# Norms at stage borders done in pairs of tiles, in one row buffer, without meetings

**Trace summary.** How to read it: one execution, slowest core, us unless ns; L and a number is a source line. 1 busy time by engine, 2 the same in 40 slices (tenths; PEclk the granted TensorE clock), 3 DMA queues, 4 the chain that set the end, 5 groups by cost and what they waited for, 6 DMA issues and landing times.

```text
span 3398.2 us, 48606 instructions
## 1 busy us (share of the span) xinstructions
PE 3100.0 (91%) x19880; PEld 2778.1 (82%) x19880; DVE 1564.4 (46%) x3110; ACT 1207.7 (36%) x2466; POOL 175.7 (5%) x138
## 2 busy tenths in 40 slices
PE   6999999979899988969999999999997899999997
PEld 6989999879677787967888898888886788977776
DVE  5555555444555536445546434322324444343333
ACT  3333333443455434334544323121222444332222
POOL 0000000000000020000000020202102000001111
PEclk9999999989899998979999999999998999999999
DMA  5222222222366642211111012121221100022332
GB/s 143 66 75 59 73 60 71 75 78 77 110 188 186 188 146 81 79 58 38 34 49 35 26 35 67 58 75 50 65 60 52 33 26 19 23 82 80 98 90 73
DMA packets 394284, 253.12 MB, mean 74 GB/s; under 512 B 22096, under 2 KB 379600, under 8 KB 394064
## 3 DMA queue, kind: packets, MB, share of 16 engines
q1 hardware_dynamic: 393424, 246.36, 24.7%
q0 software_dynamic: 640, 3.67, 0.3%
HBM read 247.89 MB, written 2.10 MB: 74 GB/s over the span
## 4 chain that ended last, share of the span: by engine, by line
PE 46%; DVE 6%; ACT 2%; issue 2%; DMA 0%; POOLq 0%; POOL 0%; DVEq 0%; SPq 0%; ACTq 0%
PE scores L391 5%; PE scores L393 5%; PE scores L392 5%; PE proj L391 5%; PE proj L393 5%; PE proj L392 5%; PE outp L1721 2%; PE outp L1995 2%; PE scores L1705 1%; PE proj L430 1%; PE tr L391 1%; PE tr L393 1%; PE tr L392 1%; PE outp L391 1%; PE outp L393 1%
## 5 line engine op out<-in xcount | busy, mean ns | idle before, releaser
L391 PE MATMUL proj<-slab_hi,hx_hi 128*128 128x384 f32 (+1 forms) x1640 | 568.4, 347 | 34.2 <-DVE slab_lo L356 17.6
L356 DVE TENSOR_TENSOR slab_lo<-raw,slab_hi 128x1536 fp32r<-128x1536 f32 (+2 forms) x272 | 424.4, 1574 | 346.9 <-ACT slab_hi L349 346.3
L393 PE MATMUL proj<-slab_hi,hx_lo 128*128 128x384 f32 (+1 forms) x1640 | 546.8, 333 | 0.0
L392 PE MATMUL proj<-slab_lo,hx_hi 128*128 128x384 f32 (+1 forms) x1640 | 546.4, 333 | 0.0
L349 ACT ACTIVATE slab_hi<-raw 128x1536 fp32r<-128x1536 f32 (+2 forms) x272 | 348.1, 1306 | 337.9 <-PE scores L393 130.6
L391 PEld LDWEIGHTS proj<-slab_hi,hx_hi 128*128 128x128 f32 x1640 | 316.2, 193 | 37.3 <-DVE slab_lo L356 18.6
L392 PEld LDWEIGHTS proj<-slab_lo,hx_hi 128*128 128x128 f32 x1640 | 316.5, 193 | 0.2
L393 PEld LDWEIGHTS proj<-slab_hi,hx_lo 128*128 128x128 f32 x1640 | 315.1, 192 | 0.0
L391 PE MATMUL proj<-hx_hi,slab_hi 128*128 128x512 f32 x480 | 198.3, 413 | 2.9 <-DVE hx_lo L456 1.8
L393 PE MATMUL proj<-hx_hi,slab_lo 128*128 128x512 f32 x480 | 189.4, 395 | 0.0
L392 PE MATMUL proj<-hx_lo,slab_hi 128*128 128x512 f32 x480 | 189.3, 394 | 0.0
(11 more groups left out here) (554 smaller groups left out, 6682.5 us busy)
## 6 DMA issues: line engine op xcount, KB each, us to landing
raw<-in_ada_w SPq DMA_DIRECT2D x96, 512.0 KB, 4.2
raw<-in_ffn_w SPq DMA_DIRECT2D x176, 256.0 KB, 3.4
raw<-in_w_in_a SPq DMA_DIRECT2D x146, 256.0 KB, 3.6
raw<-in_ffn_w SPq DMA_DIRECT2D x24, 768.0 KB, 5.7
raw<-in_w_in_b SPq DMA_DIRECT2D x50, 256.0 KB, 3.8
raw<-in_w_in_ab SPq DMA_DIRECT2D x48, 256.0 KB, 3.5
raw<-in_w_in_a SPq DMA_DIRECT2D x10, 768.0 KB, 4.6
raw<-in_w_in_b SPq DMA_DIRECT2D x10, 768.0 KB, 4.8
```

Source lines behind the costliest of these rows:

```text
L356: e.tensor_tensor(lo, src, hi.bitcast(F32), ALU.subtract).then_inc(*s_lo.up())
L391: e.matmul(dst, lh, rh, start=first, stop=False)
L392: e.matmul(dst, lh, rl, start=False, stop=False)
L393: return e.matmul(dst, ll, rh, start=False, stop=last)
```

**Old kernel.**

| what | value |
|---|---|
| PE busy, share of the span | 91% |
| DVE busy | 46% |
| ACT busy | 36% |
| mean granted TensorE clock | 0.967 |
| out projection 1 to gated mixer: end of the last product, start of the next | 857.7, 876.13 us |
| out projection 2 to the second block's first mixer | 1469.3, 1507.02 us |
| feed-forward 1 to the second mixer | 2601.3, 2637.67 us |
| end of the last product to the end of the span | 3381.0 to 3398.2 us |

**Computes.**

```python
def first_block(x, mem, ...):
    for l in range(2):
        h = rms_norm(x, norm_gain[l])
        cols = h @ (w_in_a if l == 0 else w_in_b)
        mix = dilated_mixer(cols, ...) if l == 0 else hgrn2_mixer(cols, ...)
        mem_out = memory_cross_attention(q_mem, mem, ...)
        y = jnp.concatenate([mix, mem_out], axis=-1) * jax.nn.silu(gate)
        x = x + y @ w_out
    return x

def second_block(x, c, ctx, c_ctx, ...):
    for layer in range(2):
        h_x = modulate(rmsnorm(x, norm_g[layer, 0]), mod_x[0], mod_x[1])
        h_c = modulate(rmsnorm(ctx, norm_g[layer, 0]), mod_c[0], mod_c[1])
        o_x, o_c = mixer_ab(h_x, h_c, ...) if layer == 0 else mixer_c(h_x, h_c, ...)
        x = x + mod_x[2] * o_x
        h_x = modulate(rmsnorm(x, norm_g[layer, 1]), mod_x[3], mod_x[4])
        x = x + mod_x[5] * swiglu(h_x, ...)
        if layer == 0:          # the context (256 rows) takes the same way
            ...
    return rmsnorm(x, final_g)

def modulate(h, shift, scale):
    return h * (1 + scale) + shift
```

**Patch.** One buffer `y` of six row tiles serves as mixed rows, memory rows, scaled rows and output rows. The norm of the stage behind is made in the stage ahead, two tiles at a time: in the out projections the context's norm is spread over products 2 to 7, the first pair of x tiles is squared behind products 12 and 13 and turned behind product 14. The second pair is turned at the end (gated mixer) or after the first two tiles of the following mixer. The feed-forward part does the same among its last six products, and the last one makes the final norm and the stores itself. The mixers no longer meet. The constants of the mixers are made at their twelfth slot. The out projections use four banks in place of eight for their products.

```diff
+    y = sb("rows", [P, NT + NC, D])
...
+    pair_bank = lambda k, base: banks[base + k // 2][:, k % 2 * 2 * P:(k % 2 + 1) * 2 * P]
+    def tiles_scale(e, tiles, ss, tmp, squared):
+        e.wait_ge(*s_sq.at(squared))
+        step(e, inv_rms(e, ss, D, tmp))
+        for i, (rows, scaled) in enumerate(tiles):
+            e.tensor_scalar(scaled, rows, ss[:, i:i + 1], None, ALU.mult).then_inc(*s_nrm.up())
+    def pair_turn(e, rows, base):
+        for k in range(KD):
+            for i in range(2):
+                t = e.transpose(pair_bank(k, base)[:, i * P:(i + 1) * P], rows[i][:, k * P:(k + 1) * P], ident[:, :])
+            if k % 2:
+                t.then_inc(*s_tr.up())
+    def pair_hi(e, cols, gain, shift, hi, base, turned):
+        for k in range(KD):
+            e.wait_ge(*s_tr.at(turned + k // 2 + 1))
+            e.activation(hi(k)[:, cols], pair_bank(k, base), ACT.Identity, scale=gain(k), bias=shift(k) if shift else 0.0).then_inc(*s_th.up())
+    def pair_lo(e, chunks, cols, gain, shift, hi, lo, base, hi_done):
+        for k in chunks:
+            lo_k = lo(k)[:, cols]
+            e.wait_ge(*s_th.at(hi_done + 2 * (k // 2) + 2))
+            t = e.scalar_tensor_tensor(lo_k, pair_bank(k, base), gain(k), hi(k)[:, cols].bitcast(F32), ALU.mult, ALU.subtract)
+            if shift:
+                step(e, t)
+                t = e.tensor_scalar(lo_k, lo_k.bitcast(F32), shift(k), None, ALU.add)
+            t.then_inc(*s_tl.up())
...
         def whole(program, meets=True):
             def body(e):
-                if met and meet and meets:
+                if met and (program is None or (meet and meets)):
                     e.wait_ge(s_stage.sem, met)
                 if program:
                     program(e)
```

The out projections:

```diff
+    def out_projection(layer, rows, ymix, ymem, gain, shift, context=None, tables=None, setup=None):
...
+        n_ctx = NC if context else 0
+        cx_, hi_c, lo_c, gain_c, shift_c = context or (None,) * 5
+        x_ss, x_tmp, c_ss, c_tmp = nstat(0, NT), nstat(8, 3 * NT), nstat(24, NC), nstat(32, 3 * NC)
+        scaled = [rows[:, i, :] for i in range(NT + NC)]
+        pair = lambda n: [(x[:, i, :], scaled[i]) for i in (2 * n, 2 * n + 1)]
+        cols = lambda n: slice(2 * P * n, 2 * P * (n + 1))
+        TURNED, DONE = ALL_ROWS + 2 * n_ctx, ALL_ROWS + 4 * n_ctx
...
-            e.wait_ge(*s_tl.at(5))
             for w, (c, i) in enumerate(tiles):
                 if i == 0:
                     wh, wl = pe_slab(e, "out")
-                if w >= 8:
-                    e.wait_ge(*s_evac.at(w - 7))
+                if w >= 4:
+                    e.wait_ge(*s_evac.at(w - 3))
+                else:
+                    e.wait_ge(*s_tl.at(5 + w))
                 ts = slice(i * P, (i + 1) * P)
-                for k in range(MIX // P):
+                for k in range(ALL_ROWS):
                     if w == 0:
                         e.wait_ge(*s_tl.at(k + 1))
-                    t = mm3(e, banks[(w + 4) % 8][:, 0:256], (yh(k)[:, ts], yl(k)[:, ts]), (wh[:, k, :], wl[:, k, :]), k == 0, k == MIX // P - 1)
+                    t = mm3(e, banks[4 + w % 4][:, 0:256], (yh(k)[:, ts], yl(k)[:, ts]), (wh[:, k, :], wl[:, k, :]), k == 0, k == ALL_ROWS - 1)
                 t.then_inc(*s_prod.up())
+                if context and w == 6:
+                    e.wait_ge(*s_nrm.at(NC))
+                    pair_turn(e, scaled[NT:], 0)
+                if w == 14:
+                    e.wait_ge(*s_tl.at(DONE))
+                    e.wait_ge(*s_nrm.at(n_ctx + 2))
+                    pair_turn(e, scaled[0:2], 0)
+            if not context:
+                e.wait_ge(*s_tl.at(DONE + KD))
+                e.wait_ge(*s_nrm.at(4))
+                pair_turn(e, scaled[2:4], 2)
         def act(e):
             rows_hi(e, NT, KD, x_hi, residue, 0)
...
                 if i == 0:
                     act_slab(e)
                 act_pump(e)
+                if context and w == 2:
+                    e.wait_ge(*d_tab.now())
+                    for n in range(NC):
+                        e.activation(scaled[NT + n], cx_[:, n, :], ACT.Square, accum_out=c_ss[:, n:n + 1]).then_inc(*s_sq.up())
+                if context and w == 7:
+                    e.wait_ge(*s_amp.at(8))
+                    pair_hi(e, slice(0, CTX), gain_c, shift_c, hi_c, 0, ALL_ROWS)
+                if w == 15:
+                    pair_hi(e, cols(0), gain, shift, x_hi, 0, TURNED)
+                if w >= 12:
+                    e.wait_ge(*s_evac.at(w + 1))
+                    e.activation(scaled[i], x[:, i, :], ACT.Square, accum_out=x_ss[:, i:i + 1]).then_inc(*s_sq.up())
+            if not context:
+                pair_hi(e, cols(1), gain, shift, x_hi, 2, TURNED + 4)
         def dve(e):
             rows_lo(e, NT, KD, x_hi, x_lo, residue, 0)
...
                 dve_pump(e)
                 xv = x[:, i, c * 256:(c + 1) * 256]
                 e.wait_ge(*s_prod.at(w + 1))
-                e.tensor_tensor(xv, xv, banks[(w + 4) % 8][:, 0:256], ALU.add).then_inc(*s_evac.up())
-        run(pe, act, dve, meet=False)
+                e.tensor_tensor(xv, xv, banks[4 + w % 4][:, 0:256], ALU.add).then_inc(*s_evac.up())
+                if setup and w == 1:
+                    setup(e)
+                if context and w == 4:
+                    tiles_scale(e, [(cx_[:, n, :], scaled[NT + n]) for n in range(NC)], c_ss, c_tmp, NC)
+                if context and w == 7:
+                    pair_lo(e, range(KD), slice(0, CTX), gain_c, shift_c, hi_c, lo_c, 0, ALL_ROWS)
+                if w == 13:
+                    tiles_scale(e, pair(0), x_ss[:, 0:2], x_tmp[:, 0:6], n_ctx + 2)
+                if w >= 14:
+                    pair_lo(e, range(4 * (w - 14), 4 * (w - 13)), cols(0), gain, shift, x_hi, x_lo, 0, DONE)
+            tiles_scale(e, pair(1), x_ss[:, 2:4], x_tmp[:, 0:6], n_ctx + 4)
+            if not context:
+                pair_lo(e, range(KD), cols(1), gain, shift, x_hi, x_lo, 2, DONE + KD)
+        run(pe, act, dve, None, tables, meet=False)
```

The gated mixer, and the norm stage that goes:

```diff
-            norm_turn(e, NT, y, 0, 0)
-            e.wait_ge(*s_tl.at(KD))
...
                         for k in range(2 * (s % 4), 2 * (s % 4) + 2):
+                            if p == 0:
+                                e.wait_ge(*x_normed(k))
                             t = mm3(e, proj_ps[p % 2][:, :], (wh[:, k, cs], wl[:, k, cs]), (hx_hi[:, k, :], hx_lo[:, k, :]), k == 0, k == KD - 1)
...
-            norm_squares(e, x, NT, y, x_ss)
-            norm_hi(e, NT, gain, None, x_hi, False, 0)
...
-            norm_scale(e, x, NT, y, x_ss, x_tmp, 0)
-            norm_lo(e, NT, gain, None, x_hi, x_lo, False, 0)
...
-    def norm_all(layer, a, with_ctx, y, tables=None, setup=None):
-        amp_, shift = (lambda k, c: amp[:, layer, a, k, c:c + 1]), (lambda k, c: mod[:, layer, 3 * a, k, c:c + 1])
-        gx, sx, gc, sc_ = (lambda k: amp_(k, 0)), (lambda k: shift(k, 0)), (lambda k: amp_(k, 1)), (lambda k: shift(k, 1))
-        scr = y[:, 0:NT, :]
-        cscr = y[:, NT:NTC, :] if layer == 0 else y[:, 0:NC, :]
-        x_ss, x_tmp, c_ss, c_tmp = nstat(0, NT), nstat(8, 3 * NT), nstat(24, NC), nstat(32, 3 * NC)
-        def pe(e):
-            norm_turn(e, NT, scr, 0, 0)
-            if with_ctx:
-                norm_turn(e, NC, cscr, NT, KD)
-        def act(e):
-            norm_squares(e, x, NT, scr, x_ss)
-            if setup:
-                e.wait_ge(*s_amp.at(8))
-            norm_hi(e, NT, gx, sx, x_hi, False, 0)
-            if with_ctx:
-                if tables:
-                    e.wait_ge(*d_tab.now())
-                if layer:
-                    e.wait_ge(*s_tr.at(KD))
-                norm_squares(e, cx, NC, cscr, c_ss)
-                norm_hi(e, NC, gc, sc_, c_hi, False, KD)
-        def dve(e):
-            if setup:
-                setup(e)
-            norm_scale(e, x, NT, scr, x_ss, x_tmp, 0)
-            norm_lo(e, NT, gx, sx, x_hi, x_lo, False, 0)
-            if with_ctx:
-                norm_scale(e, cx, NC, cscr, c_ss, c_tmp, NT)
-                norm_lo(e, NC, gc, sc_, c_hi, c_lo, False, KD)
-        run(pe, act, dve, None, tables)
+    def norm_columns(layer, a):
+        gain = lambda c: lambda k: amp[:, layer, a, k, c:c + 1]
+        shift = lambda c: lambda k: mod[:, layer, 3 * a, k, c:c + 1]
+        return gain(0), shift(0), gain(1), shift(1)
```

The second block's first mixer (one slot `g` is a quarter of a tile's product):

```diff
                     ah, al = tile_of(i)
+                    if g == 8:
+                        e.wait_ge(*last_scaled)
+                        pair_turn(e, [y[:, 2, :], y[:, 3, :]], 2)
                     for k in range(2 * quarter, 2 * quarter + 2):
+                        if p == 0:
+                            e.wait_ge(*first_pair(k))
+                        if p == 2:
+                            e.wait_ge(*s_tl.at(k + 1))
                         t = mm3(e, proj_ps[p % 2][:, 0:384], (ah(k), al(k)), (wh[:, k, :], wl[:, k, :]), k == 0, k == KD - 1)
...
+                    if m == 0:
```

(194 more changed lines are left out.)

7 lines of the change are left out of this document (1 added, 6 removed).

**After the run.** New time over old: 0.9883, so faster.

The changed kernel took 3360.49 us (median of 4 runs, 3359.09 to 3368.37) beside 3403.89 us for the kernel before (4 runs, 3394.0 to 3407.25): a ratio of 0.9883, 95% interval 0.9860 to 0.9907, or 43 us less. Run once more, later, it gave 3356.24 us and a ratio of 0.9872 (0.9854 to 0.9890).

The account below looks back on a forecast made before the run. TensorE was taken to bound the kernel, busy for 91% of the span and silent at borders. Gains of 5 + 23 + 19 + 5 + 4 = 56 us gave 3351 us, range 3333 to 3370.

Parts of the forecast that it names:

- border 2: Second out projection to the second block's first mixer: some 14 us in place of a 37.7 us gap, 23 us less.
- border 3: First feed-forward part to the second mixer: some 17 us in place of a 36.4 us gap, 19 us less.
- border 1: First out projection to the gated mixer: 13 us in place of 18.4, last pair's chain still exposed, 5 us less.
- The end: Last product to program end, 17 us: one square and two scaled tiles left instead of four each, 5 us less.
- The clock: TensorE's granted clock recovers less often, worth about 4 us more.
- The meetings: Stage borders: the change takes the meetings away, with no size of their own given.
- The other side: Mixers' first tiles: moved pieces hold up VectorE and ScalarE, kernel takes 3415 us; slower by over 0.5%: 0.02.

**Why the prediction was right in direction and size, and where its terms were off.**

The borders are numbered in order of time: 1 from the first out projection to the gated mixer, 2 from the second out projection to the second block's first mixer, 3 from the first feed-forward part to the second mixer. Their stretches run between instructions of TensorE that both kernels have. A meeting is a point at which an engine waits until all engines have finished the stage before.

**The whole.** The prediction was 3351 us, 56 us less than before, with a range of 3333 to 3370. Measured were 3360.49 us against 3403.89 us, 43 us less. The main cause of the gain is the border between the second out projection and the second block's first mixer: with that border alone put back the kernel took 3384.3 us (ratio 0.9965 in place of 0.9883, 27.6 us more), and the stretch around it takes 286.9 us before, 257.8 us changed and 286.5 us put back. That is 29 of the 40 us by which the spans differ. The total came nearer to the forecast than its terms did, and that is luck: border 2 gave 6 us more than forecast, which made up for about half of the 13 us that border 3 gave less.

**The mechanism.** The forecast was that TensorE stands still while rows are squared, scaled, turned and split, and that work moved among products fills this time. The rows bear it out. TensorE is busy for 3100.0 us before and 3103.8 us after, while the span falls from 3398.2 to 3358.6 us, and the waits for scaled rows fall from 56.2 us at these borders to 12.0 us. Of the 56.2 us, 46.0 lay at borders 2 and 3, and the rest at border 1. Its row, from the kernel before:

```profile
PE proj L438 <- DVE l_ymix L425: 10.2, 1, 10.2
```

No run separates the use of four banks in place of eight for the out projections' products. In the changed kernel's second out projection TensorE shows no wait for a bank.

**Border 2, forecast 23 us, measured 29.** TensorE's timeline of the changed kernel:

```profile
1466.04 1.06 PE L478 MATMUL proj<-ident,rows 128*128 128x128 f32 x8 [1.95 <-DVE rows L473]
...
1471.93 0.28 PE L395 MATMUL outp<-slab_hi,o_lo 128*128 128x256 f32 x1
1472.47 0.41 PE L393 MATMUL proj<-slab_hi,hx_hi 128*128 128x384 f32 x1 [0.26 <-issue]
...
1481.24 0.44 PE L1737 MATMUL tr<-ident,ab_ring 128*128 128x128 f32 x2 [0.18 <-DVE ab_ring L1651]
1481.51 1.91 PE L478 MATMUL scores<-ident,rows 128*128 128x128 f32 x16
...
1484.13 0.45 PE L393 MATMUL proj<-slab_hi,hx_hi 128*128 128x384 f32 x1 [0.71 <-DVE hx_lo L494]
```

The next mixer's first product starts 0.26 us behind the last one; before, 37.7 us lay between them. What is left is small and is spread: one wait of 1.95 us, 1.9 us for each set of 16 turns, and waits of 0.18 and 0.71 us. None of them lowers the clock, which is 1.00 from 1466 us to the first score at 1506.87. The prediction put turns, a short wait and the third product's pacing at some 14 us. Measured, the stretch up to the last product grew by 4.8 us (218.3 to 223.1) and the one from the first product to the first score by 3.5 (30.9 to 34.4); with the 0.26 us between the two products that is 8.6. The waits and three sets of turns (5.7 us) are in it, and the third product, whose eight chunks come every 0.78 us, VectorE's pace, and not every 0.52. Against them stands that the first products ran at the lower clock before (0.51 from 1507 to 1512 us) and no longer do.

**Border 3, forecast 19 us, measured 6 to 9.** This is the term that was mis-sized. The prediction counted the gap in front of the second mixer and did gain it: the first product follows the feed-forward's last one at once (0.26 us). The gap was 35.0 us and not 36.4, since the last product of before ends at 2602.7 us and not at 2601.3:

```profile
2602.31 0.40 PE L393 MATMUL outp<-slab_hi,f_gl 128*128 128x512 f32 x1
```

For waits, turns and pacing the prediction kept 17 us of it. Measured were about 26 us (23 in a second execution), in two places. The feed-forward's last products, among which the first pair is turned, take 5.9 us more (4.2 in the second execution): a wait of 2.25 us, the turns, and part of the time the lower clock. The mixer's head, from its first product to its first score, takes 47.4 us (46.6 and 46.7 in two more executions) where it took 27.7, and 27.7 with the border put back. These 20 us are no longer in front of the mixer but in it. Another 3 us (2 in the second execution) went earlier in the feed-forward part, which the change at this border does not touch, and what is left of the gap is the 6.0 us. Where the 20 us of the head are, by TensorE's timeline of the changed kernel:

```profile
2580.39 0.41 PE L393 MATMUL proj<-slab_hi,hx_hi 128*128 128x384 f32 x1 [0.26 <-issue]
2591.74 0.90 PE L2039 MATMUL tr<-ident,c_ring 128*128 128x128 f32 x3 [2.75 <-DVE c_ring L1651]
2592.43 3.62 PE L478 MATMUL scores<-ident,rows 128*128 128x128 f32 x16
...
2607.62 1.91 PE L478 MATMUL scores<-ident,rows 128*128 128x128 f32 x16
2610.47 0.33 PE L393 MATMUL proj<-slab_hi,s_hc_hi 128*128 128x128 f32 x1 [0.94 <-DVE s_hc_lo L494]
...
2611.25 0.33 PE L393 MATMUL proj<-slab_hi,s_hc_hi 128*128 128x128 f32 x1 [0.23 <-DVE s_hc_lo L494]
...
2612.03 0.33 PE L393 MATMUL proj<-slab_hi,s_hc_hi 128*128 128x128 f32 x1 [0.23 <-DVE s_hc_lo L494]
...
2617.67 0.90 PE L2039 MATMUL tr<-ident,c_ring 128*128 128x128 f32 x3 [0.82 <-DVE c_ring L1651]
```

- The turns of queries and keys wait 2.75, 0.93 and 0.82 us, 4.5 in all. The prediction had no such wait.
- The two sets of turns take 3.6 us, at the lower clock, and 1.9: 3.8 at the upper one. They were counted.
- The last chunks of the third tile's product come every 0.78 us, VectorE's pace, and not every 0.52: 1 us. This was counted too.
- The context tile's product is only 128 columns wide here (in the first mixer it has 384). Its chunks come every 0.78 us, VectorE's pace, while its three matmuls need 0.35, and the tile takes 6.4 us (2610.47 to 2616.9) where 24 matmuls at 0.117 us are 2.8. With the wait of 0.94 us in front that is 4.5 us.
- The lower clock makes up 2 to 5 us. With useless matmuls put into these waits, so that the clock stayed at 1.00 for the head's first 40 us, the head took 43.9 us, although they delayed the first turn by 2 us, and in a second trial with half as many 45.1 us. The kernel's time did not fall in either (ratios 0.9877 and 0.9886 beside 0.9883 and 0.9872).

Together these are 16 to 19 of the 20 us; where the last 1 to 4 us are stays open.

Why the first turn waits is seen in VectorE's timeline of the changed kernel:

```profile
2584.47 0.17 DVE L406 TENSOR_SCALAR stat<-stat 128x4 f32<-128x4 f32 x1 [2.58 <-ACT rows L2416]
...
2586.93 1.42 DVE L473 TENSOR_SCALAR rows<-x,stat 128x1024 f32<-128x1024 f32 x2
2588.26 1.41 DVE L473 TENSOR_SCALAR rows<-s_ctx,stat 128x1024 f32<-128x1024 f32 x2
2589.87 0.63 DVE L1648 TENSOR_TENSOR c_tmp<-c_ring,s_sin 128x192 f32<-128x192 f32 x2 [0.20 <-ACT c_v L2102]
```

VectorE norms four tiles behind the last product (two at border 2), from 2584.47 to 2589.7 us, and only then, in its fixed order, rotates the first tile of queries and keys that TensorE is about to turn. A run bears this out: with a meeting in front of the mixer VectorE had scaled these tiles before the mixer's first product, and the wait of 2.75 us in front of the first turn was gone, while those in front of the later turns stayed (0.93 and 0.82 us).

**The end, forecast 5 us, measured 2.7** (17.2 to 14.5 us from the last product to the end). One square in place of four and two final tiles in place of four are there as foreseen. But VectorE's gate product for the last tile comes late. The last product ends at 3344.1 us, and VectorE is still making the first pair's final rows:

```profile
3344.89 2.48 DVE L2451 SCALAR_TENSOR_TENSOR rows<-x,stat,f_fg 128x1024 f32<-128x1024 f32 x2
3347.29 0.68 DVE L1634 TENSOR_TENSOR rows<-scores,rows 128x512 f32<-128x512 f32 x1
```

So the chain behind the last product starts some 3 us late. The same fault as at border 3, in small: work that was moved forward stands in front of something more urgent on an engine with a fixed order.

**Border 1, forecast 5 us, measured 3.2** between two executions. Seven executions of the changed border give 262.6 to 270.2 us for a stretch of 272.7, so its size is uncertain by more than itself. From the last product to the next one it is 9.85 us in place of 18.4, and with 1.95 us of waiting and 2.3 us of turns before the last product that is 14, where the prediction had 13. The second pair's chain stays exposed as foreseen: TensorE waits 5.94 us for it, and turns 16 blocks at the lower clock in 3.65 us.

**The clock, forecast 4 us.** The prediction counted a clock that recovers less often as a term of its own. It is inside the stretches above and did not show in the whole: TensorE's busy time, which would fall if its matmuls ran at the upper clock for longer, did not (3100.0 to 3103.8 us). At border 2 it fell, from 230.9 to 226.2 us in the stretch; in the second mixer's head, with its granted clock of 0.79, it rose from 27.7 to 40.6, with the two sets of turns and the matmuls that VectorE paces.

**The meetings.** The prediction named them and gave them no price of their own. With the meetings alone put back in front of both mixers, and the norms still moved, the kernel took 3384.35 us (ratio 0.9955). TensorE waited 7.45 and 9.63 us in them, and the stretches around grew by 10.3 us at border 2 and 4.6 to 7.8 us at border 3. So of the 29.1 us at border 2 the moved norm alone gives 18.8 (286.9 to 268.1 us) and the dropped meeting the rest; at border 3 the moved norm alone gives 1.4 (612.4 to 611.0 us) and the dropped meeting the other 4.6. A meeting makes TensorE wait for the scaling on VectorE that was meant to run behind the next stage's first products: without it VectorE ends that scaling at 2589.7 us, 9.5 us behind the last product's end.

**The other side.** A slowdown by moved pieces holding up VectorE and ScalarE was named as the strongest risk, at 3415 us. The effect was there, at border 3 and at the end, but it cost only part of what the gaps gave.

**What to carry to other kernels.**

Work that is moved out of a gap is not gone: measure from an instruction ahead of the gap to one far enough behind it that both kernels have, since the time can turn up again among the products on both sides, as 26 of 35 us did at border 3 here. When pieces go in among products, compare their pace with the narrowest product that needs them (0.78 us a chunk against 0.35), and where an engine works in a fixed order, put them behind what TensorE waits for sooner (an order that no run here tried). And a meeting at a stage border costs what the slowest engine still has to do there (7.45 and 9.63 us here), so drop it together with the move.

**What the runs showed of the hardware that was not expected.**

The clock falls at other places from one execution to the next. In one stretch of the second mixer that no experiment touched, the time was 274.0 to 274.4 us in five profiled executions and 278.6, 281.5 and 281.6 us in three others; in the first of these three the mean granted clock of 20 us was 0.66 in place of 0.91. The same wait of 2.75 and 2.79 us was followed by the lower level in one execution of the changed kernel and not in the other. Differences of 4 to 8 us between single profiles of this kernel are therefore no evidence on a change, but a stretch around the change can be: border 2 took 257.6 to 257.8 us in all five executions that had it unchanged.

A tiny VectorE operation took 1.30 us in place of 0.17 while GpSimd worked. The timeline of the changed kernel:

```profile
2564.78 1.30 POOL L1638 TENSOR_TENSOR x<-x,rows 128x512 f32<-128x512 f32 x1 [2.13 <-DVE rows L1634]
2564.81 1.30 DVE L407 TENSOR_SCALAR stat<-stat 128x2 f32<-128x2 f32 x1
...
2566.03 0.15 DVE L408 TENSOR_SCALAR stat<-stat 128x2 int32<-128x2 int32 x1
```

The step on two numbers per partition ends with GpSimd's add. It lies in the norm's chain, at which TensorE then waits 2.25 us, and happens again at 3341.53 us. The Trainium skill, "SBUF — State Buffer", section "SBUF: two separate sides", says that VectorE, in some of its operations, and GpSimd hold a shared pair of ports by turns, and that the loser is blocked until the other's instruction ends. By that rule the step waits for the add; the trace agrees, with 1.30 us on both engines. Before the change no such chain ran beside GpSimd's adds at this border.
